# Expert weight chunks behind a down product: sent for by ScalarE on its own queue instead of by Sync

**Profiler page.** The page is one execution under the profiler, slowest core; times in us unless marked ns, Lnnn a source line. Parts: engine busy times, 40 slices in busy tenths (PEclk is TensorE's granted clock), DMA queues, the critical chain, the costliest instruction groups (busy, mean ns, idle before and its releaser), DMA issues.

```text
span 1388.6 us, 22573 instructions
## 1 busy us (share of the span) xinstructions
PE 1186.8 (85%) x9519; PEld 947.1 (68%) x9519; DVE 743.7 (54%) x1148; ACT 490.3 (35%) x674; POOL 2.9 (0%) x12
## 2 busy tenths in 40 slices
PE   7989999999574575736656999999999999999998
PEld 6979798995131221302122898899998998899997
DVE  5484855664010110101001798887777899877776
ACT  4542433422000000000000655744446565744444
POOL 0000000000000000000000000000000000000000
PEclk9999999999786877868688999999999999999999
DMA  8841303799999999999999934576665435676650
GB/s 264 283 132 35 92 4 93 251 404 370 426 427 427 425 426 427 426 426 427 426 425 399 300 123 142 163 216 190 186 182 182 140 119 159 187 204 191 187 152 31
DMA packets 180986, 349.50 MB, mean 252 GB/s; under 512 B 8141, under 2 KB 154738, under 8 KB 167955
## 3 DMA queue, kind: packets, MB, share of 16 engines
q1 hardware_dynamic: 180394, 347.40, 68.9%
q10 hardware_dynamic: 488, 0.62, 0.2%
HBM read 346.93 MB, written 3.43 MB: 252 GB/s over the span
## 4 chain that ended last, share of the span: by engine, by line
PE 59%; DMA 16%; DVE 2%; issue 2%; SPq 1%; ACT 1%; DVEq 1%; ACTq 0%
PE ps L2700 25%; PE ps L2736 11%; DMA expert_ring<-in_w_expert_up 7%; PE ps L1900 6%; DMA expert_top<-in_w_expert_up 4%; PE ps L1931 3%; DMA expert_early<-in_w_expert_up 2%; PE ps L1585 2%; DMA expert_ring<-in_w_expert_gate 2%; PE ps L1888 2%; PE ps L1945 2%; PE ps L2712 2%; PE ps L2674 2%; DMA expert_ring<-in_w_expert_down 1%; SPq L2035 1%
## 5 line engine op out<-in xcount | busy, mean ns | idle before, releaser
L1900 PE MATMUL ps<-expert_ring,w_slot 128*32 128x512 f32 x640 | 118.0, 730 | 101.8 <-DMA expert_ring<-in_w_expert_gate 48.0
L3048 DVE TENSOR_TENSOR w_lo<-expert_early,w_hi 128x2048 fp32r<-128x2048 f32 x80 | 182.8, 2291 | 26.1 <-ACT w_hi L2842 22.8
L1973 DVE TENSOR_TENSOR hT<-ps,hT 128x512 f32<-128x512 f32 x8 | 8.5, 1068 | 346.3 <-PE ps L1900 346.3
L2842 ACT ACTIVATE w_hi<-expert_early 128x2048 fp32r<-128x2048 f32 x80 | 153.0, 1918 | 56.5 <-PE ps L2736 33.8
L1900 PEld LDWEIGHTS ps<-expert_ring,w_slot 128*32 128x32 f32 x640 | 30.8, 131 | 168.9 <-issue 168.9
L2700 PE MATMUL ps<-x_hi,w_hi 128*128 128x256 f32 x960 | 134.2, 282 | 0.0
L2700 PE MATMUL ps<-x_hi,w_lo 128*128 128x256 f32 x960 | 134.2, 282 | 0.0
L2700 PE MATMUL ps<-x_lo,w_hi 128*128 128x256 f32 x960 | 132.3, 280 | 0.0
L2700 PEld LDWEIGHTS ps<-x_hi,w_hi 128*128 128x128 f32 x960 | 122.9, 188 | 3.8 <-issue 1.6
L2700 PEld LDWEIGHTS ps<-x_hi,w_lo 128*128 128x128 f32 x960 | 123.0, 190 | 0.0
L2700 PEld LDWEIGHTS ps<-x_lo,w_hi 128*128 128x128 f32 x960 | 121.0, 188 | 0.0
(11 more groups left out here) (516 smaller groups left out, 2146.4 us busy)
## 6 DMA issues: line engine op xcount, KB each, us to landing
expert_ring<-in_w_expert_gate SPq DMA_DIRECT2D x22, 2048.0 KB, 28.8
expert_ring<-in_w_expert_up SPq DMA_DIRECT2D x18, 2048.0 KB, 30.0
expert_early<-in_ffn_up SPq DMA_DIRECT2D x36, 1024.0 KB, 6.1
expert_ring<-in_w_expert_down SPq DMA_DIRECT2D x14, 2048.0 KB, 29.8
w_slot<-in_w_in SPq DMA_DIRECT2D x27, 1024.0 KB, 5.5
expert_early<-in_w_in SPq DMA_DIRECT2D x20, 1024.0 KB, 5.6
expert_early<-in_ffn_down SPq DMA_DIRECT2D x18, 1024.0 KB, 5.0
expert_early<-in_w_expert_gate SPq DMA_DIRECT2D x6, 2048.0 KB, 27.5
```

The lines of the kernel that those rows point to most:

```text
L1900: mm = pe.matmul(m.ps[rows_of(e), b, :], x_quad[:, k, rows_of(e)], w[e][:, k, :], start=(k == 0), stop=(k == KC - 1))
L2842: act.activation(w_hi[:, half_slot(l, i), :], raw_slot(m, i), ACT.Copy).then_inc(S["w_hi"], 1)
L3048: dve.tensor_tensor(w_lo[:, s, :], raw_slot(m, i), w_hi[:, s, :].bitcast(F32), ALU.subtract).then_inc(S["w_lo"], 1)
```

**Timings so far.**

| what | value |
|---|---|
| median of 3 runs | 1391.2 us (1389.97 to 1391.92) |
| profiled execution, its own time | 1390.5 us |
| profiled execution, its span | 1388.6 us |
| TensorE matmul busy | 1186.8 us (85%) |
| ScalarE busy | 490.3 us (35%) |
| Sync's queue q1 | 347.40 MB, 68.9% of the DMA engines' span |
| ScalarE's queue q10 | 0.62 MB, 0.2% |
| chain that ended last | TensorE 59%, DMA 16% |

**Task.**

```python
D_MODEL = 1024; SEQ = 256
N_EXPERTS = 32; TOP_K = 2; D_EXPERT = 512

def expert_block(args):
    xb, e = args
    hid = jax.nn.silu(xb @ w_expert_gate[e]) * (xb @ w_expert_up[e])   # 1024 x 512 each
    return hid @ w_expert_down[e]                                      # 512 x 1024
```

**Patch.** Of chunks 12 to 91, those whose slot is released by a down product (chunks 2 and 3 of up, 0 and 1 of down, of quads 1 to 6, and chunks 2 and 3 of up of quad 7) are no longer sent for by Sync. ScalarE sends for them on its own DMA queue, once it has copied out that down product. Sync sends for the others as before, now without waiting for down products between them. The last four down chunks stay with Sync, and so does everything before chunk 12.

```diff
+        def after_down(g):
+
+            n, k = divmod(g - SLOTS_R, len(CHUNKS))
+            return n if CHUNKS[k][0] == "down" else None
+
+        def loads_after_down(act, n):
+
+            for g in range(SLOTS_R + 2, QUADS * len(CHUNKS) - 4):
+                if after_down(g) == n:
+                    load_expert_chunk(act, m, a, g)
+
...
                 for g in range(SLOTS_R + 2, last_down):
-                    await_used(sp, *divmod(g - SLOTS_R, len(CHUNKS)))
-                    load_expert_chunk(sp, m, a, g)
+                    if after_down(g) is None:
+                        await_used(sp, *divmod(g - SLOTS_R, len(CHUNKS)))
+                        load_expert_chunk(sp, m, a, g)
...
                 for i in range(QUADS):
                     act_quad(act, i)
+                    loads_after_down(act, i)
                     if i == 1:
                         over = over_blocks(act)
```

**Forecast.** The prediction took bytes through the transfer engines to bound the kernel: 0 us for quads 1 to 6 plus a 1 us gap at the last quad gave +1 us, 1392.2 us, between 1388.5 and 1397.5 us.

**Effect.** About level: a run takes 0.21% more time than it did.

The change makes the kernel slightly slower: 1394.56 us against 1391.28 us for the kernel before, the medians of 20 runs each (1390.46 to 1398.3 against 1388.98 to 1393.42). The ratio is 1.0021, with a 95% interval of 1.0013 to 1.0029, so the loss is 3.3 us and clear of noise. The profiled execution after has a span of 1393.2 us and a time of 1395.04 us.

A forecast was written before the change was run, and what follows sets the result against it.

The forecast's parts named there:

- Bytes set the pace, so order costs nothing while work is queued: Quads 1 to 6: 59 us per quad at 426 GB/s; 22 us of transfers stay outstanding, so later gate products cost 0 us.
- No chunk is released earlier: Sends behind down products: Sync's waits were already in order of time and ScalarE sends a little later; nothing leaves the path.
- Two queues share evenly: Where both queues are busy, they share the engines evenly, so gate chunks land up to 12 us later and gate products follow.
- A gap of 0 to 2 us at the last quad, taken as 1 us: Last quad: late gate product delays the last down chunks, engines run dry near 741, adding 1 us straight to the end.
- The strongest other way: Whole stream: two queues move a per cent less, 4 us over 430 us, plus 2 us end gap: 1397 us; no separate chance.

**Why the prediction was right, and where its size was off.**

**What set the time.** The change costs 3.3 us (1394.56 against 1391.28 us; ratio 1.0021, interval 1.0013 to 1.0029), and the main cause is one hole in the stream of weights, at the last quad of experts. There ScalarE's queue and Sync's share the transfer engines, so Sync's last gate chunks land 10.7 us later (their product starts at 732.1 instead of 721.4 us). The last down chunks are sent only after that product, at 742.0 us, and by then the engines have all but run out of work. Their share is 0.46, 0.22 and 0.54 in three steps of 2 us, where the kernel before shows 0.95 to 1.03. With the last quad's two up chunks given back to Sync, and the other 24 of the 26 moved chunks left with ScalarE, the kernel took 1390.79 us (0.9996 of before). With those two alone moved it took 1394.87 us (1.0021), the whole loss.

**Bytes set the pace, so order costs nothing while work is queued: right.** The prediction said that a quad takes 59 us because twelve chunks of 2.1 MB at 426 GB/s take 59 us, and that a product that starts later costs nothing while transfers are outstanding. After the change a middle quad still shows a DMA share of 1.01 at 426 to 427 GB/s. Down products end later by up to 9 us (ScalarE's sends behind them are at 480.98 us, where the down product before ended at 471.61), and gate products start up to 10.8 us later (553.89 against 543.13 us), where up to 12 us was forecast. Yet the run with 24 chunks moved lost nothing.

**No chunk is released earlier: right.** Sync's waits were in order of time already. ScalarE's sends start with its second copy of the down product, so nothing was gained.

**Two queues share evenly: right in packets, in bytes only on the mean.** The forecast let the gate chunks land later on the ground that two busy queues get half of the engines each. From 712 to 730 us each queue has 50.3% of the engines' span, 3.84 and 3.85 MB. But from 725 to 730 us 84 packets each were 1.38 MB of ScalarE's and 0.75 MB of Sync's, whose packets were smaller there. That the sum came out even, and the landing of the gate chunks with it (the last arrival at 731.7 us, near the 730.5 us forecast once the late start is taken off), was in part luck. The Trainium skill, page "DMA: Bandwidth & Descriptors", section "Queues, rings and completion order", says that each transfer engine takes turns between the queues that have work, a packet at a time; the trace agrees, with 84 packets of each queue in those 5 us. Together the queues move what one did, 426 to 428 GB/s against 426 to 427. The same page of the Trainium skill, section "Issuing engines are not separate DMA queues", says that sending from several engines saves only the time of issuing. That it buys no rate is what these runs show; no run here measures what the issuing is worth.

**A gap of 0 to 2 us at the last quad, taken as 1 us: the mechanism was right and the term too small.** It measured 3.9 us of full transfer time in the profile, and 3.3 us in the medians. The step that missed is the one that read the end of the stream from one landing: "gate lands near 730.5, its product ends near 740, and the engines run dry near 741". The gate product started at 732.1 us and ended at 741.8 us, about 2 us later than forecast; some 1.5 us of that is this execution's later start of the whole mixture, which moves the end of the stream as well. More important, the engines don't run dry at one moment. The trace records 16 arrivals for each send, and the product that needs the chunk starts after the last of them. For the last up chunk in Sync's queue they come from 737.6 to 742.8 us, so the mean share is down to 0.90 in the 2 us before 738 us and to 0.46 in the 2 us before 740 us. The last arrival is even later than the next send at 742.0 us: counted from landing to send, there is no gap at all. And that send's first bytes move only 1 us later. The forecast gap leaves out the drain and this delay.

**The strongest other way, two queues moving a per cent less than one: didn't happen.** The rate is the same, and the run with 24 chunks on the second queue takes 0.9996 of the time before.

**The forecast as a whole.** It said 1392.2 us with a range of 1388.5 to 1397.5 us, and gave "within 0.2%" 0.6 and "slower" 0.28. The time, 1394.56 us, lies in the range; the ratio, 1.0021, lies just past 0.2%, with an interval on both sides of it. So the likeliest class, with 0.6, was missed by a hair, and within the error of the ratio it can't be told which side is true. The direction was right and the likeliest size 2.4 us short; the gap, which measured 3.9 us instead of 1, accounts for it.

**What stays open.** With the hole closed (two of the last four down chunks sent after the last but one down product), the kernel with the change took 1392.12 us, 1.0007 of before with an interval of 0.9998 to 1.0015. Whether 0.9 us of lateness is left can't be told from this. Nor whether the mixture's start, whose first gather is at 325.1 and 325.4 us in the two profiles without any send on ScalarE's queue and at 326.1 to 327.0 us in the four with it, belongs to the change; if so, it isn't in the total, since the kernel with 24 chunks moved starts at 326.1 us and is not slower. The runs with the change scatter more (1390.5 to 1398.3 us against 1389.0 to 1393.4 us). So do those with the last two chunks alone moved (1390.2 to 1396.3 us), but not those without a hole (1388.4 to 1391.9 us with the two given back, 1390.4 to 1393.1 us with the earlier send). A hole whose length differs from run to run would do that; its length is known from one execution of each kernel only.

**What to carry to other kernels.**

In this kernel a stream of transfers sets the pace, and moving a part of it to a second queue bought no rate; it only changed which bytes landed first. That was free where enough transfers were always queued, and it had a price at the one send that hangs on a product whose inputs have become late. So look for the place with the least in flight behind the latest wait, here the last quad. Count there from when the transfer engines begin to drain until they are full again, not from a last landing to a first send.

**What the runs showed of the hardware.**

The drain is slow, and the refill late rather than slow. In the profile after, with no send since 711 us, the engines' share falls from 1.04 (734 to 736 us) over 0.90 and 0.46 to 0.22 (740 to 742 us). After the send at 742.0 us nothing starts until 742.5 us, and from 743.0 to 743.5 us the share is 0.98. From 736 to 742 us Sync's queue is the only one of the two that moves anything, so the drain itself is that of one queue.

The 16 arrivals of one send are spread over microseconds. The last up chunk in the kernel before, on Sync's queue alone, has them from 736.4 to 740.8 us, so a spread of this size doesn't need the second queue. The last gate chunk's are spread over 4.3 us before (716.8 to 721.1 us) and over 10.7 us after (721.0 to 731.7 us), with ScalarE's two chunks in between. Which arrivals belong to which chunk is inferred from the order of the sends and from the product that starts within 0.6 us of the last one. Why some shares of a chunk are later than others isn't shown.

Two busy queues take turns by packets here, and not by bytes: 84 packets each from 725 to 730 us were 1.38 MB and 0.75 MB.

TensorE's granted clock took back the lateness of the last up product, a gain that the path couldn't use. In the kernel before, TensorE is idle for 10.55 us ahead of the last up product, and the windows from 736 to 746 us grant 0.50, its 1.2 GHz level. In the kernel after, the up product follows the gate product after 1.54 us, with a granted clock of 1.00, the 2.4 GHz level, and one of its products takes 0.59 us instead of 1.06 us. The last up product starts 2.2 us later (743.33 against 741.10 us), but the down product that follows starts slightly earlier (755.57 against 755.80 us), and then waits for its weights.
